# One stage's first loads and first products moved into the stage before it, in a decoder layer on one core

### Which function is being tuned?

```python
def hybrid_layer(h, mem, positions, ...):                # h: (1, 512, 1024) float32
    xn = rms_norm(h, g_mix)
    proj = xn @ w_in                                     # q | k | v | r,k,v and low ranks | two gates
    q, k, v = partial_rope(proj[q]), partial_rope(proj[k]), proj[v]
    attn = sliding_window_attention(q, k, v, attn_sinks) # window 128
    rwkv = rwkv7_time_mix(proj[rwkv], ...)               # delta rule, in chunks of 64 tokens
    gates = sigmoid(proj[gates])
    h = h + (gates[:D] * attn + gates[D:] * rwkv) @ w_out
    h = h + memory_cross_attention(rms_norm(h, g_cross), rms_norm(mem, g_mem), ...)
    h = h + peer_ffn(rms_norm(h, g_ffn), ...)            # 8 heads x 16 experts per token: rows gathered
    return h                                             # and a last rms_norm
```

### What was edited?

Weight block 0 of stage 2 gets a buffer of its own, `wr0`, that outlives the stages; its 16 loads are issued by SyncE in stage 1, after round 1's projections. TensorE runs fills 0 and 1 of stage 2 at the end of stage 1; ScalarE still empties them in stage 2, after the sines. In stage 2 `lo`'s load is then SyncE's first. The stores of q, k, v and of the first gate (26 issues) go from SyncE to GpSimd. SyncE loads tile 0's attention rows and first chunk half in stage 2, into `att_area` and `carry`, once they are stored, ahead of its last stores. In stage 3 the sinks' load comes first and the second chunk half is next, into `tail` and no longer `slots`. The eight slots of the gathered rows lie in `carry` (3), `wr0` (2) and `slots` (3), the cross-attention's weights in `wr0` and `slots`, and tile 0's load of gates and bonus follows `op` 1, not `op` 0.

```diff
+    def load_q(engine, dst, c, d, done):
+
+        for a in range(2):
+            engine.dma_start(dst[:, d, :].rearrange("p (g a j) -> p g a j", a=2, g=4)[:, :, a, :],
+                             w_cols[:, d, c + 256 * a:c + 256 * a + 256].rearrange("p (g j) -> p g j", g=4)).then_inc(done, 16)
...
# stage 1, SyncE
+            sp.wait_ge(low_mm, 2)
+            sp.wait_ge(pj_full, 6 + 6)
+            for d in range(KD):
+                load_q(sp, wr_first, w_blocks[0], d, first_in[d])
...
# stage 1, TensorE, at its end
+            pe.wait_ge(pj_free, 2 + 3 * KD)
+            for g in range(HEAD_FILLS):
+                for d in range(KD):
+                    if g == 0:
+                        pe.wait_ge(first_in[d], 32)
+                    mm = nc.tensor.matmul(bank[g][:, :], wr_first[:, d, g * P:(g + 1) * P], xnT[:, d, :], start=(d == 0), stop=(d == KD - 1))
+                mm.then_inc(f_full, 1)
...
# stage 2, SyncE
-                if n < 2:
+                if n == 1:
                     for d in range(KD):
-                        load_q(sp, n, c, d)
-                    if n == 0:
-                        sp.dma_start(lo[:, :, :], low_dram.rearrange("q c b m h s t -> (q c b m h) s t")).then_inc(lo_in, 16)
+                        load_q(sp, wr[1], c, d, wr_in[1])
+                elif n == 0:
+                    sp.dma_start(lo[:, :, :], low_dram.rearrange("q c b m h s t -> (q c b m h) s t")).then_inc(lo_in, 16)
...
             sp.wait_ge(att_stored, 16 * (TT + 4 * TT - 2 + 2 + TT))
+            sp.dma_start(att_area[:, 0:3 * D], att_dram[0].rearrange("p r n -> p (r n)")).then_inc(att_in, 16)
+            sp.wait_ge(first_stored, 16 * 2)
+            sp.dma_start(carry[:, 0:9 * 512], solve_dram[0, 0].rearrange("p r n -> p (r n)")).then_inc(chunk_ins[0], 16)
+            sp.wait_ge(ti_stored, 16 * (4 * TT - 2))
             sp.wait_ge(f_evac, len(fills))
...
# stage 2, TensorE
-            for i, (kind, b, g) in enumerate(fills):
+            for i, (kind, b, g) in list(enumerate(fills))[HEAD_FILLS:]:
...
# stage 3
-        base = slots if (t, b) == (0, 1) else tail
+        base = carry if (t, b) == (0, 0) else tail
...
     def slot(n):
-        return slots[:, n % NS * 2 * D:(n % NS + 1) * 2 * D]
+        r = n % NS
+        if r < 3:
+            return carry[:, r * 2 * D:(r + 1) * 2 * D]
+        return wr0[:, (r - 3) * 2 * D:(r - 2) * 2 * D] if r < 5 else slots[:, (r - 5) * 2 * D:(r - 4) * 2 * D]
...
-            chunk_loads(0, 0)
-            att_load(0)
+            sp.dma_start(sink[:, :], attn_sinks.partition_broadcast(P)).then_inc(sink_in, 16)
             chunk_loads(0, 1)
-            sp.dma_start(sink[:, :], attn_sinks.partition_broadcast(P)).then_inc(sink_in, 16)
```

More of the change, by code:

```diff
@@ L197, in build @@
     xnT = a_x("xnT", [P, KD, SEQ])
-    a_low = Arena()
-    w_low = a_low("w_low", [P, KD, 256])
     w_cols = w_in[0].rearrange("(k p) c -> p k c", p=P)
+    wr0 = nc.alloc_sbuf_tensor("wr0", [P, 4 * D], F32, side="right")
+    w_low = wr0[:, 0:2 * D].rearrange("p (k c) -> p k c", k=KD)
+    wr_first = wr0[:, :].rearrange("p (k c) -> p k c", k=KD)
+    first_in = [nc.alloc_semaphore(f"first_in{d}") for d in range(KD)]
+    f_full, f_evac = nc.alloc_semaphore("f_full"), nc.alloc_semaphore("f_evac")
+    w_blocks = [0, 512, 1024] + [OFF_GATE + 512 * n for n in range(4)]
+    HEAD_FILLS = 2
+    def load_q(engine, dst, c, d, done):
+        for a in range(2):
+            engine.dma_start(dst[:, d, :].rearrange("p (g a j) -> p g a j", a=2, g=4)[:, :, a, :],
+                             w_cols[:, d, c + 256 * a:c + 256 * a + 256].rearrange("p (g j) -> p g j", g=4)).then_inc(done, 16)
     low_w_in = nc.alloc_semaphore("low_w_in")
@@ L604, in build @@
     a1.free()
-    a_low.free()
     end_stage()
+    carry = nc.alloc_sbuf_tensor("carry", [P, 6 * D], F32, side="right")
+    att_area = nc.alloc_sbuf_tensor("att_area", [P, 4 * D], F32, side="right")
+    chunk_ins = [nc.alloc_semaphore("chunk_in0"), nc.alloc_semaphore("chunk_in1")]
+    att_in = nc.alloc_semaphore("att_in")
     a_mix = Arena()
@@ L612, in build @@
     a2 = Arena()
-    lo = a2("lo", [P, CH, CH])
+    lo = att_area[:, :].rearrange("p (s t) -> p s t", t=CH)
     ti = a2("ti", [P, CH, CH])
     upd = a2("upd", [P, CH * CH // 4])
-    wr = a2("wr", [P, 3, KD, 512])
-    qk = a2("qk", [P, 10, SEQ])
-    vt = a2("vt", [P, TT, KV * HEAD])
+    wr12 = a2("wr12", [P, 2, KD, 512])
+    wr = [wr_first, wr12[:, 0, :, :], wr12[:, 1, :, :]]
+    qk = carry[:, 0:10 * SEQ].rearrange("p (m s) -> p m s", s=SEQ)
+    vt = carry[:, 10 * SEQ:].rearrange("p (t c) -> p t c", t=TT)
     rope_tmp = a2("rope_tmp", [P, 2, SEQ])
@@ L622, in build @@
     pos_i = a2("pos_i", [P, SEQ], positions.tensor.dtype)
-    lo_in, tab_in, lo_chain, ti_ready, ti_stored, pos_ready, att_stored = (sem(n) for n in (
-        "lo_in", "tab_in", "lo_chain", "ti_ready", "ti_stored", "pos_ready", "att_stored"))
+    lo_in, tab_in, lo_chain, ti_ready, ti_stored, first_stored, pos_ready, att_stored = (sem(n) for n in (
+        "lo_in", "tab_in", "lo_chain", "ti_ready", "ti_stored", "first_stored", "pos_ready", "att_stored"))
     wr_in = [sem(f"wr_in{n}") for n in range(3)]
[L627 to L630, removed]
+    tab_done, rot_full, rope_x, rope_s, roped = (sem(n) for n in ("tab_done", "rot_full", "rope_x", "rope_s", "roped"))
     fills = ([("q", b, g) for b in range(2) for g in range(4)] + [("k", 2, g) for g in range(2)]
@@ L634, in build @@
              + [("b", 5 + b, g) for b in range(2) for g in range(4)])
[L636 to L641, removed]
     with nc.Block() as block:
@@ L649, in _ @@
                     sp.wait_ge(f_full, 1 + max(i for i, f in enumerate(fills) if f[1] == n - 3))
-                if n < 2:
+                if n == 1:
                     for d in range(KD):
-                        load_q(sp, n, c, d)
-                    if n == 0:
-                        sp.dma_start(lo[:, :, :], low_dram.rearrange("q c b m h s t -> (q c b m h) s t")).then_inc(lo_in, 16)
-                else:
[L656 to L673, removed]
+                        load_q(sp, wr[1], c, d, wr_in[1])
+                elif n == 0:
+                    sp.dma_start(lo[:, :, :], low_dram.rearrange("q c b m h s t -> (q c b m h) s t")).then_inc(lo_in, 16)
+                else:
+                    sp.dma_start(wr[n % 3], w_cols[:, :, c:c + 512]).then_inc(wr_in[n % 3], 16)
             sp.wait_ge(ti_ready, 1)
@@ L677, in _ @@
                 sp.dma_start(solve_dram[tile, b, par * CH:(par + 1) * CH, 8].rearrange("s (l t) -> l s t", t=CH),
-                             ti[lane * 8:(lane + 1) * 8, :, :]).then_inc(ti_stored, 16)
-            sp.wait_ge(ti_stored, 16 * 4 * TT)
+                             ti[lane * 8:(lane + 1) * 8, :, :]).then_inc(first_stored if tile == 0 and b == 0 else ti_stored, 16)
             sp.wait_ge(att_stored, 16 * (TT + 4 * TT - 2 + 2 + TT))
+            sp.dma_start(att_area[:, 0:3 * D], att_dram[0].rearrange("p r n -> p (r n)")).then_inc(att_in, 16)
+            sp.wait_ge(first_stored, 16 * 2)
+            sp.dma_start(carry[:, 0:9 * 512], solve_dram[0, 0].rearrange("p r n -> p (r n)")).then_inc(chunk_ins[0], 16)
+            sp.wait_ge(ti_stored, 16 * (4 * TT - 2))
             sp.wait_ge(f_evac, len(fills))
             for t in range(TT):
-                sp.dma_start(gn_dram[t, :, 0].rearrange("p (m c) -> p m c", c=P), gate_b[:, :, columns(t)]).then_inc(gates_stored, 16)
+                sp.dma_start(gn_dram[t, :, 0].rearrange("p (m c) -> p m c", c=P), gate_b[:, :, t * P:(t + 1) * P]).then_inc(gates_stored, 16)
         @block.vector
@@ L758, in _ @@
                     pe.wait_ge(f_evac, i - 1)
-                w = wr[:, b % 3, :, :]
+                w = wr[b % 3]
                 for d in range(KD):
-                    if i == 0:
-                        pe.wait_ge(first_in[d], 32)
                     st = dict(start=(d == 0), stop=(d == KD - 1))
@@ L799, in _, with columns @@
                 nc.gpsimd.tensor_tensor(rope_tmp[:, i % 2, :], qk[:, i, :], cos_t[:, :], ALU.mult).then_inc(rope_x, 1)
+            def columns(t):
+                return slice(t * P, (t + 1) * P)
+            pool.wait_ge(roped, 10)
+            for t in range(TT):
+                pool.dma_start(att_dram[t, :, 0].rearrange("p (m c) -> p m c", c=P), qk[:, 0:8, columns(t)]).then_inc(att_stored, 16)
+                for s in range(2):
+                    if t + s < TT:
+                        pool.dma_start(att_dram[t + s, :, 1, 0:512].rearrange("p (m s c) -> p m s c", m=2, s=2)[:, :, 1 - s],
+                                     qk[:, 8:10, columns(t)]).then_inc(att_stored, 16)
+                        pool.dma_start(att_dram[t + s, :, 1, 768 - 256 * s:1024 - 256 * s], vt[:, t, :]).then_inc(att_stored, 16)
+            pool.dma_start(att_dram[0, :, 1, 0:512].rearrange("p (m s c) -> p m s c", m=2, s=2)[:, :, 0],
```

(41 more changed lines are left out.)

### Where does the old version spend its time?

How to read it: one execution, slowest core, us unless ns; L and a number is a source line. 1 busy time by engine, 2 the same in 40 slices (tenths; PEclk the granted TensorE clock), 3 DMA queues, 4 the chain that set the end, 5 groups by cost and what they waited for, 6 DMA issues and landing times.

```text
span 2248.1 us, 27001 instructions
## 1 busy us (share of the span) xinstructions
PE 1488.6 (66%) x9179; PEld 710.6 (32%) x9191; DVE 1356.2 (60%) x2908; ACT 853.9 (38%) x2319; POOL 626.1 (28%) x566
## 2 busy tenths in 40 slices
PE   6999949995687666675654776655566673443433
PEld 3444424542455432334221333522223340100100
DVE  2566759940311578664667856466785646766653
ACT  2343320100432464352655445265444433433322
POOL 1111001100000243342434334253343334443441
PEclk9999969997799787789777878877678895655555
DMA  4255355146343999999999999999999999999996
GB/s 139 68 143 152 94 160 153 53 144 222 138 141 113 384 411 410 401 419 419 416 422 420 398 407 418 411 420 421 414 392 378 418 393 422 421 411 422 408 404 284
DMA packets 192869, 711.76 MB, mean 317 GB/s; under 512 B 47222, under 2 KB 96744, under 8 KB 125032
## 3 DMA queue, kind: packets, MB, share of 16 engines
q0 software_dynamic: 77696, 550.01, 60.2%
q1 hardware_dynamic: 114904, 159.89, 20.3%
q10 hardware_dynamic: 144, 0.26, 0.0%
HBM read 676.56 MB, written 33.55 MB: 316 GB/s over the span
## 4 chain that ended last, share of the span: by engine, by line
DMA 31%; PE 19%; DVE 9%; ACT 9%; issue 4%; POOL 2%; another core or an unknown queue 1%; SPq 0%; ACTq 0%; DVEq 0%; POOLq 0%
DMA slots<-in_peer_uv,expert 19%; DMA wring<-in_w_tail 11%; PE bank L1464 5%; PE bank L1352 4%; DVE slots L1958 4%; POOL slots L1160 2%; PE bank L1327 2%; PE bank L1476 1%; ACT cst L1676 1%; ACT gg L1669 1%; ACT L1664 1%; PE bank L1392 1%; DVE tail L1815 1%; DMA sink<-in_attn_sinks 1%
## 5 line engine op out<-in xcount | busy, mean ns | idle before, releaser
L1160 POOL DMA_INDIRECT slots<-in_peer_uv,expert x512 | 576.6, 1126 | 1182.1 <-PE bank L1464 779.7
L1958 DVE CUSTOM_DVE_ANT_0 slots<-slots,xr 128x1024 f32<-128x1024 f32 x512 | 616.9, 1224 | 345.4 <-DMA slots<-in_peer_uv,expert 335.7
L1464 PE MATMUL bank<-slots,cst 128*32 128x512 f32 x2048 | 402.9, 829 | 397.0 <-ACT cst L1676 396.8
L1664 ACT ACTIVATE gel<-dots 128x2 f32<-128x2 f32 x256 | 51.8, 203 | 529.9 <-DVE dots L1958 527.7
L1464 PEld LDWEIGHTS bank<-slots,cst 128*32 128x32 f32 x2048 | 51.6, 126 | 593.1 <-ACT cst L1676 541.9
L1352 PE MATMUL bank<-tail,wring 128*128 128x128 f32 x1280 | 175.3, 298 | 78.8 <-DMA wring<-in_w_tail 73.5
L1352 PEld LDWEIGHTS bank<-tail,wring 128*128 128x128 f32 x1280 | 163.6, 209 | 114.5 <-issue 74.0
L767 PE MATMUL bank<-xnT,wr 128*128 128x512 f32 x416 | 183.3, 600 | 17.9 <-DMA wr<-in_w_in 17.9
L341 PE MATMUL bank<-xnT,w 128*128 128x512 f32 x384 | 170.5, 598 | 0.0
L1676 ACT ACTIVATE cst<-cst,gg 128x32 f32<-128x32 f32 x512 | 136.6, 313 | 24.6 <-ACT gg L1669 1.5
L1669 ACT ACTIVATE gg<-gel,gate 128x1 f32<-128x1 f32 x512 | 122.8, 287 | 10.6 <-ACT gel L1664 0.4
(11 more groups left out here) (290 smaller groups left out, 2070.7 us busy)
## 6 DMA issues: line engine op xcount, KB each, us to landing
wring<-in_w_tail SPq DMA_DIRECT2D x128, 512.0 KB, 8.6
tail<-solve_dram SPq DMA_DIRECT2D x7, 2304.0 KB, 16.9
w<-in_w_in POOLq DMA_DIRECT2D x24, 512.0 KB, 4.9
wr<-in_w_in SPq DMA_DIRECT2D x5, 2048.0 KB, 7.6
solve_dram<-tok SPq DMA_DIRECT2D x32, 256.0 KB, 3.3
slots<-in_peer_uv,expert POOLq DMA_INDIRECT x512, 12.2
solve_dram<-mats SPq DMA_DIRECT2D x16, 384.0 KB, 3.0
tail<-att_dram SPq DMA_DIRECT2D x4, 1536.0 KB, 13.3
```

The source lines that it names most:

```text
L1160: pool.indirect_dma_start(slot(n), None, peer_uv, bass.IndirectOffsetOnAxis(ap=expert[:, at:at + 1], axis=0)).then_inc(row_in[n % NS], 16)
L1464: mm = nc.tensor.matmul(bank[f][32 * c:32 * c + 32, :], wdiag[:, at % 4, k, :], slot(2 * at + k)[:, D + f * 512:D + (f + 1) * 512], start= ...
L1664: nc.scalar.activation(gel[:, at % 4, :], dots[:, at % 4, :], ACT.Gelu).then_inc(gel_done, 1)
L1958: nc.vector.tensor_tensor_reduce(u_row, u_row, xr[:, g % 2, :], 1.0, 0.0, ALU.mult, ALU.add, dots[:, at % 4, k:k + 1]).then_inc(dot_done, 1)
```

### What were the times without the change?

| what | value |
|---|---|
| time, median of 3 runs | 2250.65 us (2249.1 to 2256.36) |
| the profiled execution | 2249.81 us, its span 2248.1 us |
| stage 1's last stores issued (trace) | 314.52 us, four in 2.33 us |
| stage 2: first load issued, first product | 320.83 us, 325.88 us |
| stage 2: VectorE's last step of the inversion | before 476.4 us |
| stage 3: first load issued | 535.91 us |
| TensorE busy in 330 to 400, 400 to 470, 470 to 536 us | 70.00, 70.00, 60.11 us |
| granted clock in the same three | 0.99, 1.00, 0.98 |
| TensorE busy and granted clock in 536 to 560 us | 3.84 us, 0.50 |
| SyncE issues `lo`'s load | 330.94 us |
| the page's DMA rate from about 730 us on | about 380 to 420 GB/s, DMA engines 9 tenths or more |

### What did the forecast say?

The prediction took TensorE to bound stage 2 and loads to bound stage 3's start. Its terms, 4.2 + 15.3 = 19.5 us off 2250.65, gave 2231 us, range 2225 to 2241.

### Faster or slower?

New time over old: 1.0045, so close to no change.

The changed kernel takes 2261.4 us (median of 7 runs, 2255.24 to 2272.34), the kernel before 2251.47 us beside it (7 runs, 2245.8 to 2256.36). The ratio is 1.0045, 95% interval 1.0024 to 1.0066: about 10 us slower, where 19.5 us less were forecast. The profiled execution's span is 2259.7 us.

The account below looks back on a forecast made before the run.

Parts of the forecast that it names:

- TensorE bounds stage 2: Stage 2: TensorE is busy from 325.88 us to the last fill, emptied at 530.15 us; VectorE's inversion is done before 477.
- Two fills at stage 1's end: Stage 1's end: fills end near 322 us at worst, 315 otherwise; stores bring the barrier near 320, so they are nearly free.
- 4.2 us off stage 2's fills: Stage 2: fill 2 waits until ScalarE empties fill 0 after the sines, at 335.4 us; about 4.2 us are gained.
- Tile 0's loads fit before the last fills, as SyncE no longer stores q, k and v: Stage 2's end: tile 0's loads fit before the last fills, since SyncE has no q, k, v stores before the inverses.
- 15.3 us off the time from stage 3's start to the first products of tile 0's second half: Stage 3's start: second half lands 11.1 us after issue, its products start about 12.3 us in, not 27.6: 15.3 us less.
- The strongest way to slower: 16 early loads hold SyncE about 10 us in stage 1, slow GpSimd stores delay tile 0's loads: about 2260 us; slower 0.03.
- what follows the first products of tile 0's second half moves as a whole: Stage 3 after those products: computing and loads issued by use, so it moves up whole, and so does the gather.

Follow-up runs that it names:

- block and fills alone: Changed kernel with the stores back on SyncE and tile 0's loads back at stage 3's start in their old order; 2260.75 us, ratio 1.0030 to the kernel before.
- positions first: Changed kernel with SyncE's load of the triangular matrices (`lo`) waiting at stage 2's start until the positions have landed; 2254.34 us, ratio 1.0001 to the kernel before.

### Why was the prediction wrong?

**The main cause.** The prediction held that TensorE bounds stage 2. In the changed kernel SyncE's queue does. Stage 3 starts when SyncE has issued the last stores of stage 2. It started at 557.21 us, 21.3 us later than before (535.91), while ScalarE emptied TensorE's last fill only 4.9 us later. The 21.3 us eat the 17.9 us that tile 0's rows bring afterwards. The chain is: stage 2's start, positions, VectorE's tables and inversion, the issue of the inverses' 16 stores, the issue of the gate's four stores behind tile 0's two loads. The 16 issues ended 11.5 us later, and from there to stage 3's start it took 19.7 us and not 9.9. Before, this chain stood just behind TensorE's: SyncE's last issue of the inverses ended at 526.06 us, and with some 3.8 us more until they landed (what SyncE waited with the stores on SyncE and tile 0's loads back in stage 3) that is about 530 us, an estimate, against 530.75 us for the last fill. So nearly every microsecond that the change put into it counted. Taking out the block and its two fills brought back the most: the kernel then took 2249.04 us, ratio 0.9983, against 1.0045 for the changed kernel.

**Two fills at stage 1's end were called nearly free: wrong.** One fill takes 6.87 us, so two take 13.7 and end near 322 us at the full clock; the prediction gave that as the worst case, and its 315 us is the end of one fill. They took 15.70 us, ended at 324.4 us, and stage 2 began 4.6 us later. With the block loaded in stage 1 but the fills left in stage 2, stage 2 began at 321.27 us and the kernel was level with the one before (ratio 1.0001).

**4.2 us off stage 2's fills: wrong in sign.** The step right in kind was that fill 2 waits for ScalarE and ScalarE for the sines. The prediction took the sines at 334 us, as before. But the positions, from which the sines are made, landed 9.3 us after their issue instead of 4.2, because the change put the 2 MB of `lo` beside them. Stage 2's later start and the positions together moved VectorE's first step by 9.7 us and the inversion's end by 7.8 us. With `lo` held until the positions were there, they landed in 3.1 us and the kernel was level with the one before (ratio 1.0001, against 1.0045).

**"Tile 0's loads fit before the last fills, as SyncE no longer stores q, k and v": wrong.** SyncE issued those loads at 537.59 us, after the last fill had been emptied at 535.62 us. The prediction took GpSimd's stores as out of SyncE's way. They left its instruction stream, not its DMA engines. SyncE's 16 issues took 53.24 us where they took 33.28, and ended 11.5 us later though they began 8.5 us earlier. In the five kernels with the stores on GpSimd they took 53.2 to 54.4 us, in the two with the stores back on SyncE 33.3 and 34.7. With only the stores put back the kernel took 2254.78 us beside 2253.08 before, ratio 1.0012. Part of the 7 us between that and the changed kernel's ratio belongs to other things: in the profiled execution the two fills began and ended sooner, and the stores' own share at the barrier is about 3 us. The Trainium skill, "DMA: Bandwidth & Descriptors", section "Issuing engines are not separate DMA queues", says that DMAs started by the scalar, sync or gpsimd engine run on the same 16 DMA engines and interleave. The trace agrees: while GpSimd's queue moved 6.09 MB in 1862 packets, SyncE's moved 0.43 MB in 1708. The same page's section "Queues, rings and completion order" says that an engine goes round the queues a whole packet at a time, and two nearly equal counts of packets of very different size fit it.

**That SyncE's last stores would follow their wait at once: not asked.** The gate's four stores stood behind 3.8 MB of loads, and their issue took 15.15 us, not 3.97. With the stores ahead of the loads it took 3.98 us; then tile 0's rows landed later, its second half's products came 2.5 us later than in the changed kernel, and the kernel stayed slower than before (ratio 1.0027). So most of this cost is transfer time that is needed anyway, on one side of the barrier or the other. At the barrier the loads in stage 2 cost about 11 us, the held stores; their own issue, 3.6 us, passes while the inverses' last stores land. They returned 17.9 us after it.

**15.3 us off the time from stage 3's start to the first products of tile 0's second half: right in mechanism, 2.6 us too small.** The wait on the sinks was gone, and the second half landed 8.86 us after its issue, not 11.1; why it landed sooner is not shown. The products fell from 27.6 to 9.7 us after the stage's start. What the sum left out is that the same loads would push that start back.

**The strongest way to slower, near 2260 us: close to the measured 2261.4 us, but mostly by luck.** Its first half was that the 16 early loads hold SyncE in stage 1 and delay it. They cost next to nothing: with them kept and the fills taken out, stage 2 began at 321.27 us, and with neither at 320.48. The fills, which it did not name, were the delay. Its other half, that the stores from GpSimd keep tile 0's loads from coming sooner, was near the truth in its effect. But GpSimd was not slow: it had issued all its stores by 500.0 us, and it was SyncE's own small stores that went slowly beside them.

**From there to the end.** The prediction held that what follows the first products of tile 0's second half moves as a whole. In the table "mark" is the start of these products, in one traced execution of each kernel. It bears the prediction out in five of the six variants, but not in the changed kernel:

| variant | mark against before, us | time against before, us, from the ratio |
|---|---|---|
| changed kernel | +3.4 | +10.1 |
| stores back on SyncE | -1.9 | +2.7 |
| block and fills alone | +7.6 | +6.8 |
| block and fills undone | -4.1 | -3.8 |
| gate's stores ahead of the loads | +5.9 | +6.1 |
| positions first | -0.95 | +0.2 |
| no fills in stage 1 | -0.5 | +0.2 |

In the changed kernel the lower end of the interval is 5.4 us, so 2 us or more beyond the mark's 3.4 are not placed. With the stores back on SyncE 4.6 us are not placed; in the traced execution of that kernel the fills began and ended early, which moved its mark forward. The changed kernel's profile was 8.2 us slower than the one before from the mark to the end. All six variants' profiles were slower there too, by 2.5 to 11.5 us, and all keep the new places of the buffers. But in five of them the ratio and the mark agree within 1.2 us, so a cost of the new places would have to be small, and single profiles do not name the cause. That part stays open, and with it why two of the variants returned 10 us by the ratios and only 4 us by the mark.

### What carries over to other kernels?

Ask of each barrier which queue reaches it last, and add up that queue's issues with their lengths, not only the engine that computes. Moving stores to another engine's queue frees the first engine's instructions but not the DMA engines: here 6 MB of GpSimd's stores stretched 16 small issues of SyncE from 33 to 53 us. And a small load that heads a long chain should be issued alone, before the large one that nothing waits for yet.

### What did the runs show of the hardware?

- SyncE's issue of a store isn't of fixed length. Four stores of 512 KB took 3.97 us behind nothing (3.98 and 3.97 in two variants) and 14.1 to 15.15 us behind 3.8 MB of loads on the same queue, in five kernels. Whether the order in the queue or the busy DMA engines hold it was not separated.
- One 128 KB store with 256-byte rows took about 2.1 us to issue alone (33.3 us for 16) and up to 12.8 us beside 6 MB of another queue's stores.
- A load of 256 KB landed in 3.1 us alone, 4.2 us beside loads of 128 KB, and 9.3 us beside one of 2 MB, although it was on ScalarE's queue and the large one on SyncE's.
- Moving 2 MB of loads into stage 1 in 16 issues (11.96 us of SyncE's queue) cost at most 0.8 us there: stage 2 began at 321.27 us with them and at 320.48 without.
